# Centring the recurrent heads' values once, and summing the weights in a column beside them

## The edit

The values are stored with room for one column of ones beside each head's 128 columns (GpSimd writes the ones at the start). ScalarE empties each head's 128 columns by itself. VectorE subtracts from each value row its mean over the head's features, once, before the pooling. The value matmuls then take 129 columns, and their outputs hold the centred numerators and the sum of the weights side by side. A head's output takes 4 x 176 columns of PSUM, so that even and odd heads share a bank; the tile in that bank comes last in each head and waits until the head before was scaled. The ten matmuls against ones, the per-head reduction and the per-head subtraction go. Squares and scaling read PSUM.

```diff
@@ -341,7 +341,27 @@
         qk = region(1)
         conv = qk
         x_low, mixed_low = low_region(2), low_region(5)
-        v_tok, o_gate = region(3, 0, ST), region(3, 2048, ST)
+        o_gate = region(3, 2048, ST)
+
+        def values_at(t, h):
+
+            at, r = 257 * (2 * t + h // 2) + 128 * (h % 2), 3
+            if t == ST - 1 and h == HEADS - 1:
+                at, r = 3632, 4
+            return arena[:, r, at + h % 2:at + h % 2 + DH], arena[:, r, at:at + DH + 1]
+
+        def values_of(h, tiles):
+
+            at = 257 * (h // 2) + 129 * (h % 2)
+            return arena[:, 3, 0:514 * tiles].rearrange("p (t n) -> p t n", t=tiles)[:, :, at:at + DH]
+
+        def weighted(h):
+
+
+
+
+            at = 512 * 4 if h % 2 == 0 else 512 * 5 + 336
+            return psum.rearrange("p b n -> p (b n)")[:, at:at + 176 * ST].rearrange("p (t n) -> p t n", t=ST)
         u_pad = arena[:, 4, 0:528]
         pool_a = arena[:, 4, 528:1056]
         pool_b = arena[:, 4, 1056:1584]
...
@@ -473,8 +493,7 @@
         s_exp = sem("decay_exp")
         s_tri = sem("decay_masked")
         s_decay = sem("decay_weighted")
-        s_num, s_den = sem("num_filled"), sem("den_filled")
-        s_cen, s_denr = sem("head_centred"), sem("den_read")
+        s_num, s_denr = sem("num_filled"), sem("den_read")
         s_sq = sem("head_squares")
         s_rv = sem("inverse_var")
         s_rstd = sem("rstd")
...
@@ -561,7 +580,7 @@
 
                 b = modulation_slot(u)
                 if u in (MOD_EARLY + 1, MOD_EARLY + 2):
-                    sp.wait_ge(s_den, HEADS - 2 + u - MOD_EARLY)
+                    sp.wait_ge(s_num, HEADS - 2 + u - MOD_EARLY)
                 elif u >= 3:
                     sp.wait_ge(s_mod, u - 1 if u == MOD_EARLY else u - 2)
                 sp.dma_start(mod_in[b].rearrange("p k n -> p (k n)"), ins["stream"][BASE["mod"] + u])\
...
@@ -731,6 +750,10 @@
                                pattern=[[-1, P]], channel_multiplier=1).then_inc(s_const, 1)
             pool.iota(iota[:], pattern=[[1, P]], base=0, channel_multiplier=0,
                       allow_small_or_imprecise_dtypes=True).then_inc(s_const, 1)
+            pool.memset(arena[:, 3, 0:257 * 7].rearrange("p (i n) -> p i n", i=7)[:, :, DH:DH + 1], 1.0)\
+                .then_inc(s_const, 1)
+            pool.memset(values_at(ST - 1, HEADS - 2)[1][:, DH:DH + 1], 1.0).then_inc(s_const, 1)
+            pool.memset(values_at(ST - 1, HEADS - 1)[1][:, 0:1], 1.0).then_inc(s_const, 1)
 
             def modulation(u):
 
...
@@ -1091,22 +1114,16 @@
 
             def head(h):
 
-                d = decays[h % 2]
+                d, o = decays[h % 2], weighted(h)
                 pe.wait_ge(s_decay, ST * (h + 1))
                 if h >= 2:
-                    pe.wait_ge(s_cen, h - 1)
-                for t in range(ST):
+                    pe.wait_ge(s_hn, h - 1)
+                for t in range(ST) if h % 2 == 0 else (1, 2, 3, 0):
+                    if h and t == (0 if h % 2 else ST - 1):
+                        pe.wait_ge(s_hn, h)
                     for j in range(t + 1):
-                        ins_ = mm(psum[:, 4 + h % 2, P * t:P * t + P], d[:, j, P * t:P * t + P],
-                                  v_tok[:, j, P * h:P * h + P], j == 0, j == t)
+                        ins_ = mm(o[:, t, 0:DH + 1], d[:, j, P * t:P * t + P], values_at(j, h)[1], j == 0, j == t)
                 ins_.then_inc(s_num, 1)
-                if h:
-                    pe.wait_ge(s_denr, h)
-                for t in range(ST):
-                    at = ST * h + t
-                    for j in range(t + 1):
-                        ins_ = mm(psum[:, 6, at:at + 1], d[:, j, P * t:P * t + P], ones[:, 0:1], j == 0, j == t)
-                ins_.then_inc(s_den, 1)
 
             def turned(h):
 
...
@@ -1117,6 +1134,7 @@
                     ins_ = mm(psum[:, 7, P * t:P * t + P], centred[h % 2][:, t, :], ident[:], True, True, tr=True)
                 ins_.then_inc(s_turn, 1)
 
+            pe.wait_ge(s_const, 12)
             largest(0)
             scores(0)
             for h in range(HEADS):
...
@@ -1144,8 +1162,6 @@
                         turned(HEADS - 1)
                     if last and n % 2 == 1:
                         used()
-            pe.wait_ge(s_cen, HEADS)
-            pe.wait_ge(s_denr, HEADS)
             pe.wait_ge(s_ho, HEADS)
             modulation(MOD_EARLY, bk_d)
             mix_at = bk_d.filled.n
...
@@ -1692,10 +1708,13 @@
                 if n in (1, 3, 5):
                     modulation_products(n + 1)
                     modulation_products(n + 2)
+            note["v"] = bk.filled.n
             for u in range(2):
                 for t in range(ST):
                     o = take()
-                    empty(o[:, 0:COLS], v_tok[:, t, COLS * u:COLS * u + COLS])
+                    for n in range(2):
+                        ins_ = act.activation(values_at(t, 2 * u + n)[0], o[:, DH * n:DH * n + DH], ACT.Identity)
+                    bk.emptied.inc(ins_)
                 split()
                 modulation(4 + 2 * u)
                 network(u)
...
@@ -1732,7 +1751,7 @@
 
                 act.wait_ge(s_largest, h + 1)
                 if h >= 2:
-                    act.wait_ge(s_den, h - 1)
+                    act.wait_ge(s_num, h - 1)
                 for j in KEYS:
                     act.activation(decays[h % 2][:, j, P * j:S], psum[:, 2, P * j:S], ACT.Exp,
                                    bias=acol[:, 0, j, h:h + 1]).then_inc(s_exp, 1)
...
@@ -1742,9 +1761,9 @@
             for h in range(HEADS):
                 if h + 1 < HEADS:
                     exps(h + 1)
-                act.wait_ge(s_cen, h + 1)
+                act.wait_ge(s_denr, h + 1)
                 for t in range(ST):
-                    act.activation(squares[:, t, :], centred[h % 2][:, t, :], ACT.Square,
+                    act.activation(squares[:, t, :], weighted(h)[:, t, h % 2:h % 2 + DH], ACT.Square,
                                    accum_out=head_stat(h, 3)[:, t:t + 1]).then_inc(s_sq, 1)
                 rstd(head_stat(h, 2), head_stat(h, 2))
                 if h:
...
@@ -2159,6 +2178,26 @@
                 network(n)
             split()
 
+            def along(columns):
+                return columns.rearrange("p (t o) -> p t o", o=1).broadcast_to([P, columns.shape[1], P])
+
+            def centre_values(h):
+
+                mean, own = head_stat(h, 0), ST if h < 2 else ST - 1
+                do(dve.tensor_reduce(mean[:, 0:own], values_of(h, own), AX, ALU.add))
+                if own < ST:
+                    do(dve.tensor_reduce(mean[:, own:ST], values_at(own, h)[0], AX, ALU.add))
+                after()
+                do(ts(mean, mean, -1.0 / DH, ALU.mult))
+                after()
+                tt(values_of(h, own), values_of(h, own), along(mean[:, 0:own]), ALU.add)
+                if own < ST:
+                    tt(values_at(own, h)[0], values_at(own, h)[0], mean[:, own:ST].broadcast_to([P, DH]), ALU.add)
+
+            dve.wait_ge(s_ea, note["v"] + 2 * ST)
+            for h in range(HEADS):
+                centre_values(h)
+
             dve.wait_ge(s_mod, MOD_EARLY)
             do(dve.memset(u_pad[:, 0:16], 0.0))
             for g in range(4):
...
@@ -2182,9 +2221,6 @@
                 low(mixed_low[:, 4 + g, :], mixed[:, 4 + g, :], f_high[:, 4 + g, :])
             dve.wait_ge(s_ea, note["acol"])
 
-            def along(columns):
-                return columns.rearrange("p (t o) -> p t o", o=1).broadcast_to([P, ST, P])
-
             def weigh(h):
 
                 score_of = [psum[:, 0, :], psum[:, 1, P:S], psum[:, 3, 2 * P:S], psum[:, 1, 0:P]]
...
@@ -2194,21 +2230,14 @@
                     d = decays[h % 2][:, j, P * j:S]
                     stt(d, score_of[j], DH ** -0.5, d, ALU.mult, ALU.mult).then_inc(s_decay, 1)
 
-            def centre(h):
-
-                mean, over = head_stat(h, 0), head_stat(h, 1)
-                o, den = psum[:, 4 + h % 2, :].rearrange("p (t n) -> p t n", t=ST), psum[:, 6, ST * h:ST * h + ST]
+            def floor(h):
+
+                over, den = head_stat(h, 1), weighted(h)[:, :, DH * (1 - h % 2)]
                 dve.wait_ge(s_num, h + 1)
-                do(dve.tensor_reduce(mean, o, AX, ALU.add))
-                after()
-                do(ts(mean, mean, -1.0 / DH, ALU.mult))
-                after()
-                tt(centred[h % 2], o, along(mean), ALU.add).then_inc(s_cen, 1)
-                dve.wait_ge(s_den, h + 1)
-                do(dve.tensor_copy(over, den))
-                after()
-                stt(over, den, -1.0, over, ALU.mult, ALU.max).then_inc(s_denr, 1)
+                dve.tensor_copy(over, den).then_inc(s_denr, 1)
                 dve.wait_ge(s_denr, h + 1)
+                do(stt(over, over, -1.0, over, ALU.mult, ALU.max))
+                after()
                 do(tt(over, over, acol[:, 1, :, h], ALU.max))
                 after()
```

(5 more changed lines are left out.)

## What the kernel has to compute

```python
v = z[..., 2 * M:3 * M].reshape(B, S, H, dh)        # S = 512, H = 4 heads, dh = 128
...
p = jnp.exp(log_d - m_t[..., None]) * jnp.einsum('bhcld,bhcsd->bhcls', q, k)
inter = jnp.exp(log_inter - m_t)
num = (jnp.einsum('bhcls,bhcse->bhcle', p, v)
       + inter[..., None] * jnp.einsum('bhcld,bhcde->bhcle', q, C_prev))
den = p.sum(-1) + inter * jnp.einsum('bhcld,bhcd->bhcl', q, n_prev)
h = num / jnp.maximum(jnp.abs(den), jnp.exp(-m_t))[..., None]
...
mu = h.mean(-1, keepdims=True)
var = jnp.square(h - mu).mean(-1, keepdims=True)
h = (h - mu) * lax.rsqrt(var + LN_EPS) * head_norm_g.reshape(H, dh).astype(jnp.float32)
h = h.reshape(B, S, M) * jax.nn.sigmoid(o_pre.astype(jnp.float32))
```

## Baseline

| | before |
|---|---|
| median of three runs | 2189.38 us |
| profiled execution, its own time | 2192.26 us |
| its span in the trace | 2190.5 us |
| busy: TensorE matmul / VectorE / ScalarE / GpSimd | 1973.9 / 781.7 / 537.0 / 236.3 us |
| mean granted TensorE clock | 0.977 |
| the heads | about 176 to 219 us of the span |

### Profiler output for the unedited kernel

One profiled execution on the slowest core, in us unless ns is written; L12 is line 12 of the kernel. 1 busy time (PEld: TensorE's weight loads), 2 busy tenths in 40 slices (PEclk: granted clock), 3 DMA queues, 4 the chain that ended last, 5 costly groups with the idle time before them and its releaser, 6 DMA issues.

```text
span 2190.5 us, 26435 instructions
## 1 busy us (share of the span) xinstructions
PE 1973.9 (90%) x10436; PEld 1205.6 (55%) x10436; DVE 781.7 (36%) x1323; ACT 537.0 (25%) x919; POOL 236.3 (11%) x174
## 2 busy tenths in 40 slices
PE   8899999998998989999999998888979798888887
PEld 6777797785544467879978443333323232333333
DVE  5436463445444447558845201010111020010103
ACT  5665573231221235221234100000000000000002
POOL 2661520002111110004300000000000000000000
PEclk9899999989999999999999999999999999999999
DMA  6451541076999973312216599999999999999994
GB/s 264 185 200 39 211 154 58 1 291 259 423 422 422 415 276 127 124 61 94 71 70 264 231 412 421 414 421 417 418 419 416 422 413 422 413 422 414 421 416 176
DMA packets 123678, 630.73 MB, mean 288 GB/s; under 512 B 11691, under 2 KB 28459, under 8 KB 68940
## 3 DMA queue, kind: packets, MB, share of 16 engines
q1 hardware_dynamic: 109068, 598.65, 67.8%
q10 hardware_dynamic: 11136, 18.61, 2.3%
q0 software_dynamic: 3392, 12.32, 1.5%
HBM read 608.83 MB, written 20.71 MB: 287 GB/s over the span
## 4 chain that ended last, share of the span: by engine, by line
PE 54%; DMA 29%; DVE 6%; ACT 5%; issue 2%; POOL 2%; SPq 1%; ACTq 0%; DVEq 0%; POOLq 0%
PE psum L844 52%; DMA arena<-in_w 14%; DMA ring<-in_w 8%; DMA ring<-in_moe 4%; PE psum L842 2%; DMA ring<-in_stream 1%; DVE weights_low L2019 1%; ACT arena L1581 1%; ACT weights_high L1599 1%; DVE arena L2027 1%; DVE arena L2019 1%; POOL arena L739 1%; ACT arena L1640 1%; SPq L555 1%; ACT arena L1616 1%
## 5 line engine op out<-in xcount | busy, mean ns | idle before, releaser
L844 PE MATMUL psum<-ring,arena 128*64 128x512 f32 x3048 | 685.3, 597 | 89.4 <-DMA ring<-in_w 58.4
L844 PEld LDWEIGHTS psum<-ring,arena 128*64 128x64 f32 x3048 | 239.4, 137 | 508.3 <-issue 503.1
L1581 ACT ACTIVATE arena<-psum 128x512 f32<-128x512 f32 (+2 forms) x205 | 110.7, 553 | 1012.4 <-PE psum L844 978.6
L844 PE MATMUL psum<-arena 128*64 128x512 f32 (+5 forms) x1138 | 294.1, 558 | 49.2 <-DMA arena<-in_w 43.8
L844 PE MATMUL psum<-arena_low,weights_high 128*128 128x512 f32 (+1 forms) x704 | 249.2, 373 | 0.0
L844 PEld LDWEIGHTS psum<-arena 128*64 128x64 f32 (+2 forms) x1138 | 126.1, 157 | 214.9 <-issue 204.3
L844 PE MATMUL psum<-features_high_part,weights_high 128*128 128x512 f32 x576 | 228.3, 396 | 17.5 <-DVE weights_low L2019 13.1
L844 PE MATMUL psum<-features_high_part,weights_low 128*128 128x512 f32 x576 | 226.0, 392 | 0.0
L2019 DVE TENSOR_TENSOR arena<-psum,arena 128x512 f32<-128x512 f32 (+2 forms) x48 | 28.9, 603 | 377.4 <-PE psum L844 284.1
L2019 DVE TENSOR_TENSOR weights_low<-ring,weights_high 128x2048 fp32r<-128x2048 f32 (+1 forms) x47 | 110.9, 2363 | 116.7 <-ACT weights_high L1599 112.5
L844 PEld LDWEIGHTS psum<-arena_low,weights_high 128*128 128x128 f32 x704 | 128.9, 189 | 22.3 <-issue 0.2
(11 more groups left out here) (267 smaller groups left out, 1885.2 us busy)
## 6 DMA issues: line engine op xcount, KB each, us to landing
ring<-in_w SPq DMA_DIRECT2D x288, 1024.0 KB, 23.6
arena<-in_w SPq DMA_DIRECT2D x96, 1024.0 KB, 26.1
ring<-in_moe SPq DMA_DIRECT2D x93, 1024.0 KB, 19.0
ring<-in_stream SPq DMA_DIRECT2D x53, 1024.0 KB, 6.2
arena<-in_stream SPq DMA_DIRECT2D x16, 1024.0 KB, 4.9
in_spectra<-ring ACTq DMA_DIRECT2D x8, 1024.0 KB
ring<-in_spectra SPq DMA_DIRECT2D x8, 1024.0 KB, 5.9
y_places<-arena ACTq DMA_DIRECT2D x15, 512.0 KB, 8.6
```

The lines of the kernel that those rows point to most:

```text
L844: ins_ = pe.matmul(o, lhs, rhs, start=start, stop=stop)
L1581: bk.emptied.inc(act.activation(dst, o, func, **more))
```

## Forecast, written ahead of the run

The chain was taken to run through GpSimd's modulation sums until 157 us, then TensorE in the heads. 2189.4 - 8.7 (heads) + 3.5 (centring) + 0.6 (evictions) = 2184.8 us, range 2179.5 to 2189.5.

## On the chip

New time over old: 0.9978, so close to no change.

The changed kernel takes 2186.07 us (median of 17 runs) beside 2190.3 us for the kernel before on the same chip: ratio 0.9978, 95% interval 0.9972 to 0.9985. By this ratio, which weighs all the runs, that is 4.8 us less (3.3 to 6.1); the two medians alone differ by 4.2 us.

The account below looks back on a forecast made before the run.

Parts of the forecast that it names:

- Heads: 8.7 us expected: Four heads: one-column matmuls gone saves about 6.9 us for heads 0 to 2, squares starting earlier about 1.8 us.
- may fall less: Heads: without the one-column matmuls TensorE's granted clock, 0.60 behind them, may fall less; no size given.
- Centring: 3.5 us expected: Before the pooling: four VectorE additions interleaved with seven GpSimd sums push the pooling's start back by about 3.5 us.
- Evictions: 0.6 us expected: ScalarE, near the chain: eight evictions of 256 columns become sixteen of 128, costing about 0.6 us more.
- I expect the net to arrive whole: After the heads: later stages start relative to the heads' end, so the whole net gain reaches the kernel's time.
- The other side, about 2190.5 us: Centring and heads: centring waits cost 6 us, clock falls, new waits leave 5 us of gain; about 2190.5 us.
- the new waits for scaled heads: Heads: the last value tile waits until the head before is scaled; in the opposing case this helps limit gain to 5 us.

## Looking back

### Why the prediction was nearly right

**The outcome and its main cause.** Forecast 2184.8 us, in a range of 2179.5 to 2189.5; measured 2186.07 us. The gain was forecast at 4.6 us and came out at 4.8 us (3.3 to 6.1). That the two lie so near is in part luck: the heads gave 1.3 us less than forecast, and the centring and the evictions cost 1.1 and 0.6 us less. The main cause of the gain is that the heads lost two limits at once. TensorE was busy without a pause there, and 9.2 us of it were 40 matmuls against one column; close behind it stood the path through VectorE and ScalarE: reduction, subtraction, squares, square root, exponentials. With the sums of weights taken out alone, the stretch from the pooling to the last head's gate went from 61.41 to 59.83 us, and TensorE waited 7.7 us more for VectorE and ScalarE than before. With the path shortened and the one-column matmuls kept, it took 62.44 us. With both, 54.01 us. The timed runs point the same way: ratios of 0.9996 and 1.0005 for the halves, 0.9978 for both.

**Heads: 8.7 us expected, 7.4 us measured.** The prediction added up 6.9 us for the one-column matmuls of three heads, 2.29 us each, and 1.8 us for squares that start earlier. (It spoke of 20 matmuls per head; they are 10 matmuls in 20 instructions, at the same price.) That the one-column matmuls lay on the chain was right for the kernel before: its chain of waits stays on TensorE there. But the two terms do not add. They stand for two paths side by side, and the 9.2 us of one-column matmuls are worth only 1.6 us without the shorter path. The prediction named ScalarE's table loads, squares and exponentials as the next limit, and the profile after shows the chain there, 6.9 and 7.4 us per head, but it put no price on it. The squares start some 1.5 us earlier, not 1.8: they stood 1.65 us behind VectorE's first step after the values, and now stand 0.19 us behind it. The new total is near the forecast one, but not by the forecast sum.

**Clock: "may fall less", right but loose.** The step was that the clock, seen at a mean of 0.60 behind the one-column matmuls, may fall less without them; it had no term in the sum. In the kernel before the granted clock fell to its lower level (0.50, 1.2 GHz) in three stretches of the heads, and all three lay on the chain. Two of them:

```profile
180.19 4.66 PE L844 MATMUL psum<-arena 128*128 128x512 f32 x28
...
187.96 6.34 PE L844 MATMUL psum<-arena 128*128 128x512 f32 x28
...
197.90 6.33 PE L844 MATMUL psum<-arena 128*128 128x512 f32 x28
```

Each cost some 1.7 us there. In the changed kernel's profile two fell, and one of them cost the chain as much:

```profile
180.09 6.32 PE L867 MATMUL psum<-arena 128*128 128x512 f32 x28
...
187.39 4.66 PE L867 MATMUL psum<-arena 128*128 128x512 f32 x28
```

So up to 3.3 us of the 7.4 (an estimate, two falls of 1.7 us) may be falls that did not come, and no run held the clock fixed to tell. That they came less because the one-column matmuls went is not shown: with these left out of the kernel before, two stretches still came, one of them in head 0's values (6.34 us). In the changed design three profiles had equal instructions in the heads, with two, two and one falls: as changed, without the centring, and with its multiply folded in they took 54.01, 56.45 and 52.25 us. The values of head 0 with the scores of head 1 took 6.32, 7.63 and 4.66 us in them. So the heads' time differed by 4.2 us with equal instructions, nearly the whole net gain, and the 7.4 us of one pair of profiles is good to some 2 us at best.

**Centring: 3.5 us expected, 2.36 us measured.** The mechanism was right: VectorE and GpSimd took turns, and the pooling came later. The term was mis-sized. It had the four additions alone push the pooling back, by 3.5 us, and the small multiplies pass. In fact three of the four multiplies waited (2.33, 0.55 and 2.29 us instead of 0.17), and the additions behind them held up three GpSimd sums, by 0.53, 0.55 and 0.40 us: the 1.5 us by which GpSimd's last sum ended later. VectorE still owed 0.9 us of work then, and that makes the 2.36 us. The centring's passes took VectorE 12.2 us with their waits (7.7 us had been forecast without), but all but 0.9 us of that lay beside GpSimd's sums. With the centring left out the stretch was 20.15 us again, as in the kernel before; with multiply and addition in one pass 21.66 instead of 22.51 us.

**Evictions: 0.6 us expected, 0.0 us measured.** The step was that ScalarE's sixteen evictions of 128 columns, in place of eight of 256, cost 0.6 us near the chain. Those of the second unit took 1.38 us where 1.16 us had been, and they are on the chain in both profiles.

```profile
102.50 1.38 ACT L1716 ACTIVATE arena<-psum 128x128 f32<-128x128 f32 x8
...
105.71 2.79 DVE L2038 TENSOR_TENSOR weights_low<-ring,weights_high 128x2048 fp32r<-128x2048 f32 x1 [10.18 <-ACT weights_high L1615]
```

But the VectorE subtraction behind them waits for a GpSimd sum in both kernels; it took 2.79 us after and 3.03 us before, and so took the 0.22 us up. From the last eviction of the first unit to GpSimd's last four groups of sums it is 47.16 us after and 47.14 us before. The step missed the wait that stood behind the evictions.

**"I expect the net to arrive whole": right by the timed runs.** The step was that later stages keep their distance from the heads' end. -7.4 + 2.4 = -5.0 us, and 4.8 us timed, with the 2 us of doubt above on the first term. The pair of profiles alone would have misled: 2.5 us of their 3.6 us difference arose before 137 us, where a kernel with the old program had the same 2.5 us, and 2.5 us were lost again between 800 and 831 us, where rows gathered by DMA came 1.25 us later (12.95 against 11.70 us) and matmuls ran at the lower clock for longer; 1.4 us went in small steps elsewhere.

**The other side, about 2190.5 us.** This was the case against the gain: every step of the centring waits for GpSimd (6 us), the clock falls in the longer gap, and the new waits for scaled heads eat into the gain. Three of the four small multiplies did wait, but the whole centring cost 2.36 us and not 6. The clock part came true without a price: TensorE ran out of work in the longer gap, and from 157.08 to 163.08 us its mean granted clock was 0.81, but the exponentials started 18.83 us after the pooling, 18.84 us before the change. The new waits for scaled heads held TensorE up for 0.2 us.

```profile
157.08:163.08 6.00, 3.93 (x17) 2.62 (x17) 5.06 (x12) 3.06 (x4) 0.00 (x0) 0.81 0.95 400
```

(Profile after: stretch, us, busy TensorE, weight loads, VectorE, ScalarE, GpSimd, granted clock, DMA share, GB/s.)

**Left open.** Why the clock fell in one execution and not in another with the same instructions was not tried. The timed intervals of the changed kernel (0.9972 to 0.9985) and of it without centring (0.9950 to 0.9978) touch, so the 2.36 us rest on the traces. How much of the heads' 7.4 us is the clock stays open between 0 and 3.3 us by the estimate above.

### What to carry to other kernels

Before a matmul batch on the chain is cut, ask how far behind it the next path stands: here 9.2 us of TensorE's work were worth 1.6 us alone, and 7.4 us (in one pair of profiles, falls of the clock included) once the path through VectorE and ScalarE was shortened too. Idle time of VectorE beside a busy GpSimd is not free: additions, subtractions and even a multiply of 4 columns there wait for a whole GpSimd instruction, or make one wait; of the centring's passes only the reductions did neither. Where the gain is a few microseconds, compare stretches by their own length from a common event, since two executions differed by 2.5 us before the change acted.

### What the runs showed of the hardware

- A float32 matmul against one column cost nearly as much as one against 129: 20 instructions in 2.29 us (0.115 us each) beside 18 in 2.17 us (0.121 us); against 128 columns 20 took 2.40 us (0.120 us). So on TensorE the sum is nearly free in a column of ones beside the values. The Trainium skill, page "TensorE: Matmul & The Clock Gate", section "LDWEIGHTS (loading the stationary operand)", gives a weight load in ns as its columns divided by 1.2, by which we estimate 107 ns for 128 columns. The trace is near that: 20 weight loads took 2.31 us in each such batch, 0.116 us each, about the pace of the one-column matmuls.
- A VectorE multiply of 4 columns took 2.33 us beside a GpSimd sum, 0.17 us without; reductions of 512 columns took 0.67 and 0.68 us beside one.
- The same instructions of the heads took 52.25, 54.01 and 56.45 us in three profiles, with one, two and two stretches of the granted clock at its lower level. The longest, 10 us at 0.50 (20 to 30 us behind the pooling's start in the run without centring), came after TensorE had been busy for 2.49 of 4 us (14 to 18 us behind it); the run with the folded multiply was busy for 2.48 us there and had no fall.
